# Dilated stage of a decoder layer: a row of its own for the out-projection weights, an earlier load of the first keys, and other lengths in the turns

**Profiler page.** One profiled execution on the slowest core, in us unless ns is written; L12 is line 12 of the kernel. 1 busy time (PEld: TensorE's weight loads), 2 busy tenths in 40 slices (PEclk: granted clock), 3 DMA queues, 4 the chain that ended last, 5 costly groups with the idle time before them and its releaser, 6 DMA issues.

```text
span 2554.5 us, 47651 instructions; the slowest of 8 cores (2535.0 to 2554.5 us)
## 1 busy us (share of the span) xinstructions
PE 2298.1 (90%) x13424; PEld 954.7 (37%) x13424; DVE 1945.8 (76%) x2854; ACT 1991.8 (78%) x2749; POOL 374.6 (15%) x355
## 2 busy tenths in 40 slices
PE   5888599999657889999899989998999999999999
PEld 2444245544412333333233323333333333333444
DVE  4888566865878778988888888888888887888432
ACT  4666478887667779799889887998899789899262
POOL 3567312212600000000000000000000000000010
PEclk9999799999658989999999999999999999999999
DMA  8851223334323976456426642764365376355473
GB/s 190 205 136 56 89 86 123 93 108 104 108 83 119 175 153 127 130 123 134 108 94 130 137 91 83 132 133 112 99 113 104 115 157 113 91 114 106 141 139 84
DMA packets 142587, 302.60 MB, mean 118 GB/s; under 512 B 32640, under 2 KB 71680, under 8 KB 140288
## 3 DMA queue, kind: packets, MB, share of 16 engines
q0 software_dynamic: 34432, 104.35, 25.4%
q1 hardware_dynamic: 107904, 195.21, 23.9%
HBM read 336.73 MB, written 67.11 MB: 158 GB/s over the span
## 4 chain that ended last, share of the span: by engine, by line
PE 66%; DVE 9%; issue 8%; DMA 7%; ACT 6%; POOL 2%; DVEq 0%; ACTq 0%; SPq 0%; another core or an unknown queue 0%; POOLq 0%
PE pb L1054 20%; PE pb L1068 12%; PE pb L979 6%; PE pb L1008 5%; PE pb L623 5%; PE pb L994 4%; PE pb L992 4%; PE pb L1032 3%; PE pb L560 2%; PE pb L602 2%; POOL t L399 1%; DMA W<-w_in 1%; PE pb L248 1%; DMA oa<-osb 1%; DVE P L704 1%
## 5 line engine op out<-in xcount | busy, mean ns | idle before, releaser
L1054 PE MATMUL pb<-h2T,ring 128*128 128x512 bf16 x2816 | 676.6, 381 | 15.2 <-DMA ring<-wgu 9.8
L1100 ACT ACTIVATE E<-pb 128x1024 bf16<-128x1024 f32 (+1 forms) x576 | 561.9, 975 | 102.4 <-PE pb L979 81.8
L1054 PEld LDWEIGHTS pb<-h2T,ring 128*128 128x128 bf16 x2816 | 252.4, 98 | 356.4 <-issue 96.1
L1214 DVE TENSOR_TENSOR E<-E,X 128x2048 bf16<-128x2048 bf16 x256 | 312.8, 1222 | 56.6 <-ACT X L1111 54.8
L730 POOL DMA_DIRECT2D ring<-wgu x176 | 93.3, 530 | 1711.9 <-PE pb L1054 1698.6
L1111 ACT ACTIVATE X<-pb 128x1024 bf16<-128x1024 f32 (+1 forms) x288 | 281.3, 977 | 80.5 <-PE pb L994 76.8
L1068 PE MATMUL pb<-Wd,actT 128*128 128x512 bf16 x1408 | 335.7, 382 | 6.6 <-DVE actT L1263 6.6
L1105 ACT ACTIVATE sp<-sp 128x1024 bf16<-128x1024 bf16 (+1 forms) x288 | 291.0, 1014 | 6.6 <-DVE sp L1204 5.6
L979 PE MATMUL pb<-q,kv 64*128 64x512 bf16 (+1 forms) x1152 | 224.9, 386 | 38.8 <-ACT E L1100 31.0
L1177 DVE TENSOR_SCALAR E<-E 128x2048 bf16<-128x2048 bf16 (+1 forms) x288 | 190.0, 660 | 48.5 <-ACT E L1100 48.0
L1204 DVE TENSOR_TENSOR sp<-E 128x1024 bf16<-128x1024 bf16 (+1 forms) x288 | 190.4, 661 | 46.4 <-DVE E L1197 34.1
(11 more groups left out here) (100 smaller groups left out, 3300.7 us busy)
## 6 DMA issues: line engine op xcount, KB each, us to landing
ring<-wgu POOLq DMA_DIRECT2D x176, 512.0 KB, 6.0
kv<-kv SPq DMA_DIRECT2D x144, 256.0 KB, 3.1
xs<-x SPq DMA_DIRECT2D x32, 512.0 KB, 6.4
xr<-x SPq DMA_DIRECT2D x32, 512.0 KB, 4.3
x<-xr SPq DMA_DIRECT2D x32, 512.0 KB, 2.9
xy<-x SPq DMA_DIRECT2D x32, 512.0 KB, 3.8
out<-xy SPq DMA_DIRECT2D x32, 512.0 KB, 2.9
hT_d<-hT SPq DMA_DIRECT2D x8, 1024.0 KB, 5.9
```

The source lines that it names most:

```text
L1054: m = e.matmul(K.banks[MIX.bank[(kind, n)]], lhsT=K.ring[n % 3][:, c, sl(1 if up else 0, 128)], rhs=K.h2T[t % 2][:, c, :], start=(c == 0), ...
L1100: e.activation(out=K.E[i % 4][:, par, :, seen(i)], in_=K.pb[0][:].rearrange("p (h t) -> p h t", h=2)[:, :, seen(i)], func=AF.Exp).then_inc ...
L1214: a = e.tensor_tensor(out=ei[:].rearrange("p r h t -> p r (h t)"), in0=ei[:].rearrange("p r h t -> p r (h t)"), in1=K.X[n % 2][:].rearrang ...
```

**Timings so far.**

- median of 3 runs: 2556.75 us (2553.54 to 2557.96)
- profiled execution: 2556.07 us, span of its slowest core 2554.5 us
- spans of the 8 cores: 2535.0 to 2554.5 us
- PE busy: 2298.1 us, 90% of the span
- ACT busy: 1991.8 us, 78%
- DVE busy: 1945.8 us, 76%
- POOL busy: 374.6 us, 15%
- mean granted TensorE clock by core: 0.953 to 0.960 of full speed

**Reference program.**

```python
S, D = 4096, 1024            # tokens, width; 8 + 8 heads of 64; D_FF 2816
h = rmsnorm(x)
proj = h @ w_in              # q, k, v of 8 dilated heads, then q, k, v of 8 stick-breaking heads
qa, ka = rope(rmsnorm(qa)), rope(rmsnorm(ka))
# dilated: for (window, r) in (128,1), (512,4), (2048,16): tokens regrouped by residue mod r,
# each block of 128 queries sees its own and the previous block of keys; branches merged
# by their softmax denominators
o_dil = dilated_attention(qa, ka, va)
# stick-breaking: 128-query blocks against all earlier keys
o_sb = stick_breaking(qs, ksb, vs)
mixed = concat(rmsnorm(o_dil), rmsnorm(o_sb))
x = x + mixed @ w_out
x = x + swiglu(rmsnorm(x))
```

**Change tried.**

1. In the rows of the plan a unit's scores get 0.75 us where the queries are read with a stride from `qkT` (dilation 1, and dilation 16 of the first pair) and 0.35 us elsewhere (0.3 for all before), its products 0.5 us (0.42) and the crossing product 0.2 us (0.15).
2. The eight loads of out-projection weights leave the row `pf` and form a row `wl`. They wait for the scores of unit 143, as before, and no longer stand behind `pf` 0.
3. `pf` 0, the first keys and queries of mix, waits for the stores of the first token group (the first 8 `ko` and the first `so`), no longer for all 64 and 8.
4. The waits for all these stores stand at the end of the stage's SyncE program.

```diff
-        S.append((("S", u), 0.3, [("ex", u - 2), ("qs", -1 if n is None else n)]))
+        S.append((("S", u), 0.75 if n is None else 0.35, [("ex", u - 2), ("qs", -1 if n is None else n)]))
...
-        PV.append((("PV", u), 0.42, [("mp" if u % 4 == 3 else "mk", u), ("vl", 3 * p + k)] + ([freed_by(u - 2)] if first else [])))
+        PV.append((("PV", u), 0.5, [("mp" if u % 4 == 3 else "mk", u), ("vl", 3 * p + k)] + ([freed_by(u - 2)] if first else [])))
         if not a["last"]:
-            PV.append((("PX", CROSS.index(u)), 0.15, [freed_by(u - 1)]))
+            PV.append((("PX", CROSS.index(u)), 0.2, [freed_by(u - 1)]))
...
-    early = [("S", 3 * PAIR_UNITS - 1), ("ko", 63), ("so", 7)]
-    pf.append((("pf", 0), 4.0, early))
+    early = [("S", 3 * PAIR_UNITS - 1)]
+    pf.append((("pf", 0), 4.0, early + [("ko", 7), ("so", 0)]))
     for c in range(8):
-        pf.append((("pf", 1 + c), 6.0, early[:1] + [("ws", c - 2)]))
-        ws.append((("ws", c), 3.1, [("pf", 1 + c)]))
-    ring.append((("rg", 0), 2.0, early[:1]))
+        wl.append((("wl", c), 6.0, early + [("ws", c - 2)]))
+        ws.append((("ws", c), 3.1, [("wl", c)]))
+    ring.append((("rg", 0), 2.0, early))
     return {"PE": [PV, S, vs], "ACT": [a_ev, a_rec, a_out, ex, qs], "DVE": [d_ev, d_div, d_out, mk], "POOL": [ring, mp, ws],
-            "SP": [vl, od, hl, ko, so, pf]}
+            "SP": [vl, od, hl, ko, so, pf, wl]}
...
-        elif n == 0:
+        elif kind == "pf":
             e.wait_ge(K.s_sc, 3 * PAIR_UNITS)
             for k in range(4):
-                e.wait_ge(K.s_ko[k], 16 * 16)
-            for k in range(2):
-                e.wait_ge(K.s_so[k], 16 * 4)
+                e.wait_ge(K.s_ko[k], 16 * 2)
+            e.wait_ge(K.s_so[0], 16)
...
         else:
-            c = n - 1
-            if c >= 2:
-                e.wait_ge(K.s_wo, c - 1)
-            e.dma_start(out=K.xr[c % 2][:], in_=K.wout_d[sl(c, 128), :]).then_inc(K.s_wf[c % 2], 16)
+            e.wait_ge(K.s_sc, 3 * PAIR_UNITS)
+            if n >= 2:
+                e.wait_ge(K.s_wo, n - 1)
+            e.dma_start(out=K.xr[n % 2][:], in_=K.wout_d[sl(n, 128), :]).then_inc(K.s_wf[n % 2], 16)
     for k in range(2):
         e.wait_ge(K.s_odo[k], 16 * 16)
+        e.wait_ge(K.s_so[k], 16 * 4)
+    for k in range(4):
+        e.wait_ge(K.s_ko[k], 16 * 16)
```

More of the change, by code:

```diff
@@ L488, in dil_streams @@
     mp = []
-    vl, od, hl, ko, so, pf, ring, ws = ([] for _ in range(8))
+    vl, od, hl, ko, so, pf, wl, ring, ws = ([] for _ in range(9))
     for p in range(4):
```

**After the run.** The kernel needs nearly the same time, 0.38% more.

| | before | after |
|---|---|---|
| median of 8 runs | 2556.92 us | 2565.78 us |
| ratio, 95% interval | | 1.0038 (1.0027 to 1.005) |
| profiled execution, slowest core | 2554.5 us | 2564.3 us |
| mean span of the 8 cores, profiled | 2544.6 us | 2554.3 us |

The kernel became slower by 0.38%, about 9.7 us. (Some executions of this program on 8 cores are disturbed by some per cent; ratios leave them out, a plain median of few runs does not.)

A forecast was written before the change was run, and what follows sets the result against it. It took TensorE to limit the dilated stage until the projections run out. Spreading them saves at most 24 us, of which it took a third, 8 us, and 0 us for the keys: 2548.5 us, range 2537 to 2560 us.

The forecast's parts named there:

- the step that it priced at nothing: End of the dilated stage: keys waiting for fewer stores only keep the gain from being undone, 0 us by itself.
- the earlier weights: Near the stage's end: 8 scalings of 3.36 us on GpSimd come some 50 us earlier, worth 0 to 2 us.
- The step on TensorE in the first three quarters: Dilated stage, 340 to 690 us: projections spread behind later units, at most 24 us less; a third taken, 8 us.
- the tail can take them: Dilated stage's tail: 0.3 to 0.4 of TensorE's 64 us slice is idle, about 22 us, room for the moved projections.
- The recorded way to slower: End of the dilated stage: five projections with stores alone behind the last unit, some 12 us, 2568 us; slower had chance 0.19.

**Why the prediction was wrong.**

It forecast 2548.5 us, faster by 8 us. The kernel took 2565.78 us, slower by 0.38% (ratio 1.0038, 1.0027 to 1.005), outside its range.

**The main cause** is the step that it priced at nothing: keys, queries and out-projection weights are loaded once three quarters of the 192 units (blocks of dilated attention) are through their scores, and no longer after the projections' last stores, some 48 us earlier on core 7, the slowest of the kernel after (592.64 against 640.41 us). It called the earlier keys "0 us by itself" and the earlier weights a gain of 0 to 2 us. In fact these loads (1.25 MB and the first two of 0.5 MB each) were issued within 5 us ahead of an output store of 128 KB, just where the first feed-forward weights (`ring`, 1.5 MB) and the values of the last head pair are loaded too. Output stores there took 16.0 us in the median from issue to landing (9.7 us before, same core), and there are only two output buffers: the next division, the eviction that needs its place in the accumulator `acc`, and the products waited, 12.0 us of idle TensorE on core 7 and 10.1 to 12.8 us on the 8 cores, where before it waited 2.1 to 5.7 us. At the same place GpSimd waited 15.4 us (core 7) for the first weights with a unit's mask behind it. The size is shown by the runs: with TensorE's order kept and these loads released 8 units later the ratio fell from 1.0038 to 1.001, and released 22 units later the dilated stage took 412.7 us instead of 421.9, 9.2 us less; with the loads early and the old lengths, where no projection was moved to the end, the kernel was still slower by 0.45% (1.0019 to 1.007), its stage by 10.9 us. Neither wait alone explains it: a third output buffer took the first away on every core and left a ratio of 1.003, since TensorE then waited 11.0 us for the mask on GpSimd; holding back only the weights by 8 units left 1.0038, since the store was still issued behind the keys.

The Trainium skill, page "DMA: Bandwidth & Descriptors", section "Queues, rings and completion order", says that on each DMA engine the descriptors of one issuer's queue are consumed in ring order. By that rule the store's descriptors are taken up after those of the loads in front of it, and the traces agree: 16.0 us behind the loads, and a median of 11.1 us (the same core, loads released 8 units later) where they were issued behind the stores. They do not separate the order in the queue from the amount of data in flight: in both cases the 16 DMA engines were 90% busy or more in most slices of those 20 to 25 us.

**The step on TensorE in the first three quarters was right in direction, and in size by luck.** It took 8 us, a third of 24 us, for the projections moved away from there; the time from the first scores until three quarters of the units are through theirs went from 307.1 to 298.4 us, 8.7 us less, and 8.9 us less with the loads 22 units later. But the third was chosen and not read from a row, and the 24 us, meant as a bound, were too few: about 12 of the 96 projections started behind that point before and about 29 after, and the 17 that moved are by estimate 32 us of TensorE, at the 1.90 us that one takes in the timeline.

**The step "the tail can take them" was wrong.** It counted TensorE's idle time in the tail, 22 us, and took it for room. In the kernel before, VectorE was 92% busy there (650 to 690 us, mean of 8 cores) with masks, additions and divisions, and TensorE mostly waited for it (7.1 of its 11.0 us of waits there, core 7). This was to be read in the trace before: the waits that the prediction quoted, ScalarE for products and products for the mask, end at VectorE. Operations added on VectorE in the tail of the kernel before, which raised its busy time by 11.4 us, made the stage 8.4 us longer. A projection brings VectorE an eviction of 0.69 us for every second one, and on TensorE 1.90 us ahead of a unit's scores. The exponentials from 590 us on, which before waited for products, now wait for scores. Core 7, before, after, and with the loads released 22 units later (busy us, mean ns, idle before and what ended it):

```profile
L669 ACT ACTIVATE P<-pb 128x1024 bf16<-128x1024 f32 (+1 forms) x52 | 47.8, 944 | 23.1 <-PE pb L563 21.4 <-PE pb L602 1.1
```

```profile
L669 ACT ACTIVATE P<-pb 128x1024 bf16<-128x1024 f32 (+1 forms) x50 | 45.7, 942 | 15.4 <-PE pb L602 15.4
```

```profile
L674 ACT ACTIVATE P<-pb 128x1024 bf16<-128x1024 f32 (+1 forms) x46 | 42.2, 946 | 18.1 <-PE pb L607 18.1
```

So with the loads out of the way 6.6 of the 8.9 us were paid back and 0.7 us more went at the end. The stage gained 1.7 us, which is about its uncertainty. How the 6.6 us divide between VectorE's evictions and TensorE's own time was not separated: in the kernel after both were nearly full from 650 to 690 us, VectorE 86% and TensorE 83% busy.

**The recorded way to slower came with the right time for another reason.** It put five projections and their stores behind the last unit at 12 us, 2568 us in all; its own factors, 5 x 8 x 0.39 us, make 15.6 us. The last matmul of the projections did start 11.1 us after the last scores. But the last unit's own mask, products, additions and division need that time too: from the last scores to the next stage it took 15.6 us before and 16.3 us after, 0.7 us and not 12. Besides, eight matmuls of a projection take 1.90 us in the timeline and not 8 x 0.39 us, as their modelled durations overlap.

Open: of the 9.7 us in the total the dilated stage shows 7.5. In the next stage, mix, the time from first to last scores was 3.4 us longer, and the rest of the kernel 1.2 us shorter. That the change did this to mix is not shown: two kernels with the same early loads, the one with a third output buffer and the one with the old lengths, had 1641.4 and 1641.8 us there, as the kernel before had (1641.9).

**What to carry to other kernels.**

An early load is not free because its data is not yet needed: ask which small transfers on the path are issued behind it on the same queue, and which engine will sit on its semaphore with other work behind. Idle time of an engine in a stretch is room only if the engine that it waits for has some too; follow the waits to the one that is full before moving work there. When two waits run side by side, removing one brings back little, so an experiment that clears one has to be read in the trace and not by its time alone. When added work is to show which engine sets the pace, add up all its durations and do not multiply their median: some took three times as long as the others.

**What the runs showed of the hardware.**

Some masks and divisions on VectorE took about twice as long or more while GpSimd scaled the out-projection weights. Kernel before, core 7, around the two scalings from 684.99 to 691.61 us:

```profile
684.99 6.62 POOL L749 TENSOR_SCALAR Wo<-xr,wcol_sb 128x1024 bf16<-128x1024 f32 x2
```

```profile
686.09 1.52 DVE L719 TENSOR_TENSOR odt<-acc,rden 128x512 bf16<-128x512 f32 x1
688.92 1.51 DVE L704 TENSOR_TENSOR P<-P,dm 128x1024 bf16<-128x1024 bf16 x1
...
695.73 0.68 DVE L704 TENSOR_TENSOR P<-P,dm 128x1024 bf16<-128x1024 bf16 x1
699.22 0.68 DVE L719 TENSOR_TENSOR odt<-acc,rden 128x512 bf16<-128x512 f32 x1
```

The same operations take 0.68 us and 1.5 us, but not each one that meets a scaling is slow. In the kernel before, all 8 cores, 595 to 705 us, the 60 masks of this shape with nothing beside them on GpSimd took 0.67 to 0.70 us. The 68 that lay wholly within a scaling took 0.96 us in the mean, yet 0.68 in the median. The 70 that overlapped GpSimd's work in part took 1.28 us in the mean, and 2.62 at most. Divisions within a scaling took 1.24 us in the mean (24 of them), against 0.69 with nothing beside them. (GpSimd's spans are rough.) Evictions of projections on VectorE, which read PSUM, stayed at 0.67 to 0.70 us within a scaling (24, kernel after).

So the scalings at the end of the kernel before cost VectorE time where it is full, and on core 7 16 masks from 650 to 690 us took 1105 ns in the mean before, 14 took 834 ns after. Loading the weights earlier moved this cost to the start of the last quarter more than it took it away: VectorE's busy time in the whole stage fell from 276.3 to 274.0 us. What that is worth in the stage was not measured alone. The Trainium skill, page "GPSIMD Engine Reference", section "1. Specifications", says that GpSimd shares its SBUF interfaces with VectorE, with contention for VectorE instructions that have two SBUF inputs. The mask and the division both have two, the projection's eviction has none, and the trace agrees as to which of them can be slow.
